# Weight units held in seven first buffers and multiplied split, half of the position transform taken before the projections end, own tokens loaded in four pieces

### Which function is being tuned?

```python
def hybrid_layer(x, norm1_g, w_in, b_gate, rpb, w_fa, w_nb, w_out,
                 norm2_g, w_up, conv_w, conv_b, w_down):
    b, s, _ = x.shape                     # 1, 2048, 1024
    h = rms_norm(x, norm1_g)
    proj = h @ w_in
    u_f, q, k, v, g = jnp.split(proj, [o1, o2, o3, o4], axis=-1)   # 512, 512, 512, 512, 2048
    g = jax.nn.sigmoid(g.reshape(b, s, N_BRANCHES, D_MODEL) + b_gate)
    a_branch = fourier_mix(u_f) @ w_fa    # real part of a 2-D DFT: all positions, 128 channels of a group
    n_branch = neighbourhood_attention(q, k, v, rpb) @ w_nb
    mixed = g[:, :, 0] * a_branch + g[:, :, 1] * n_branch
    x = x + mixed @ w_out
    h2 = rms_norm(x, norm2_g)
    up = depthwise_conv_seq(h2 @ w_up, conv_w, conv_b)
    val, gate = jnp.split(up, 2, axis=-1)
    x = x + (jax.nn.silu(gate) * val) @ w_down
    return x
```

### What does the change do?

- `WHOLE` goes from 19 to 7: units 7 to 18 are split into head and tail like the later ones. The first seven units have seven raw buffers of their own (`w_early` is room in the ring `w`, which is not in use so early).
- `x_own` is loaded in four pieces, the first ahead of unit 0.
- Groups 0 and 1 of the tokens are transformed (`first_tiles`) after units 11 to 15; ScalarE copies these partial sums to `at_f`. Groups 2 and 3 follow after the third query (`last_tiles`), and VectorE adds the parts. `comb` has room for three groups, so group 3 takes the place of group 0.
- VectorE adds the own squares over the 8 tiles before one TensorE product; VectorE scales the gates straight from PSUM, and ScalarE's copies of them go. Half of the transform's tails go to GpSimd.

```diff
-WHOLE = FIRST["q_last"]
+WHOLE = 7
+TAKEN = 3
+PARTS_AFTER = {11: range(0, 4), 12: range(4, 9), 13: range(9, 13), 14: range(13, 15), 15: range(15, 16)}
+JOBS = []
+for _s in range(FIRST["q_last"]):
+    JOBS.append(("unit", _s))
+    JOBS += [("part", _d) for _d in PARTS_AFTER.get(_s, ())]
 RAW, RING = 3, 3
+XC_PIECES = 4
...
+        with ExitStack() as ctx:
+            w_early = alloc(ctx, "w_early", [P, 2 * RING, D])
...
-            comb = alloc(ctx, "comb", [P, NT, CLASSES, D])
+            comb = alloc(ctx, "comb", [P, TAKEN, CLASSES, D])
+            at_f = alloc(ctx, "at_f", [P, DFT_TILES, HALO])
...
-        TOKENS_AFTER = {1: (0, 1), 2: (2, 3), 3: (4, 5), 4: (6,), 5: (7,), 6: (8,), 7: (9, 10), 8: (11,), 9: (12,), 10: (13, 14),
-                        11: (15,)}
-        TABLES_AFTER = 14
-
-
-        SQUARES_AFTER = {0: (3,), 1: (4, 5), 2: (6,), 3: (7,), 4: (8,), 5: (9, 10), 6: (11,), 7: (12,), 8: (13, 14), 9: (15,)}
-        ROOT_AFTER, SCALE_AFTER, SPLIT_AFTER = (0, 3, 6, 9), (1, 4, 7, 10), 14
+        TOKENS_AFTER = {1: (0,), 2: (1, 2), 3: (3, 4), 5: (5,), 6: (6,), 7: (7,), 8: (8,), 10: (9,), 12: (10,), 13: (11,),
+                        14: (12, 13), 15: (14, 15)}
+        TABLES_AFTER = 11
...
+        def job_bank(kind, n):
+            return JOBS.index((kind, n)) % 4
+        def wait_bank(engine, kind, n):
+            before = JOBS.index((kind, n)) - 4
+            if before >= 0:
+                kind, n = JOBS[before]
+                if kind == "part":
+                    engine.wait_ge(part_done, n + 1)
+                elif n < 2 * KD:
+                    engine.wait_ge(gate_lin, n + 1)
+                else:
+                    engine.wait_ge(q_f, 3 * (n - FIRST["q"] + 1))
...
+        def home(s):
+            return s if s < WHOLE else (s - WHOLE) % RAW
+        def loads_of_home(s):
+            return 1 if s < WHOLE else 2 + (s - WHOLE) // RAW
         def source(s):
 
-            return w_raw[:, s % RAW].rearrange("p (k c) -> p k c", c=P)
+            if home(s) < RAW:
+                return w_raw[:, home(s)].rearrange("p (k c) -> p k c", c=P)
+            return w_early[:, {3: 4, 4: 5, 5: 0, 6: 1}[s]].rearrange("p (k c) -> p k c", c=P)
...
             def load_unit(s):
-                if s >= RAW:
-                    if s - RAW < WHOLE:
-                        sp.wait_ge(unit_done, s - RAW + 1)
-                    else:
-                        wait_tail(sp, s - RAW)
-                sp.dma_start(w_raw[:, s % RAW], a["weights"][s]).then_inc(raw_in[s % RAW], 16)
+                if WHOLE <= s < WHOLE + RAW:
+                    sp.wait_ge(unit_done, s - WHOLE + 1)
+                elif s >= WHOLE + RAW:
+                    wait_tail(sp, s - RAW)
+                sp.dma_start(source(s).rearrange("p k c -> p (k c)"), a["weights"][s]).then_inc(raw_in[home(s)], 16)
...
+            sp.dma_start(vecs[:, :], a["vecs"]).then_inc(const_in, 16)
+            load_own(0)
             load_unit(0)
-            sp.dma_start(vecs[:, :], a["vecs"]).then_inc(const_in, 16)
-            for i in range(2):
-                half = slice(i * KD * HALO // 2, (i + 1) * KD * HALO // 2)
-                sp.dma_start(gates[:, half], a["x_own"][:, half]).then_inc(xc_in[i], 16)
+            for i in range(1, XC_PIECES):
+                load_own(i)
...
+            for s in range(WHOLE, FIRST["q_last"] + RING):
+                w_tails(s)
             channel_tails()
-            for s in range(WHOLE, FIRST["nb"]):
+            for d in range(1, DFT_TILES, 2):
+                dft_tail(d)
+            for s in range(FIRST["q_last"] + RING, FIRST["nb"]):
...
+            dve.wait_ge(sq_done, 1)
+            V.tensor_reduce(tmp[:, 0], sq_c.rearrange("p k t -> p t k"), AX.X, ALU.add).then_inc(sumsq_in, 1)
+            dve.wait_ge(hc_head, 1)
+            V.tensor_tensor(hc[:, 1], xg[:, :, :], f32(hc[:, 0]), ALU.subtract).then_inc(hc_tail, 1)
...
             def gate_linear(m):
 
-                dve.wait_ge(gate_raw, m + 1)
-                V.tensor_tensor(gate[:, m], gate[:, m], rstd_c[:, :], ALU.mult).then_inc(gate_lin, 1)
+                dve.wait_ge(unit_done, FIRST["gate"] + m + 1)
+                if m == 0:
+                    dve.wait_ge(xg_done, KD)
+                V.tensor_tensor(gate[:, m], ps[:, job_bank("unit", FIRST["gate"] + m), 0:HALO], rstd_c[:, :],
+                                ALU.mult).then_inc(gate_lin, 1)
...
+                if i >= TAKEN:
+                    dve.wait_ge(part_mm, DFT_TILES)
...
+            def dft_sum(d):
+                m = d % KD
+                dve.wait_ge(dft_mm, d + 1)
+                dve.wait_ge(part_done, d + 1)
+                V.scalar_tensor_tensor(summed(d), classes_out(dft_bank(d)), g1[:, m:m + 1], part_of(d), ALU.mult,
+                                       ALU.add).then_inc(at_sum, 1)
...
+            gate_linear(0)
+            gate_linear(1)
+            gate_linear(2)
+            norm_tile(0)
+            gate_linear(3)
+            fold(0, 0)
+            gate_linear(4)
+            fold(0, 1)
...
+            norm_tile(3)
+            gate_linear(15)
+            fold(3, 0)
+            fold(3, 1)
+            query_tile(0)
+            butterfly(3, 0)
+            query_tile(1)
+            butterfly(3, 1)
+            query_tile(2)
             for d in range(DFT_TILES):
-                dft_tail(d)
-                if d in QUERIES_AFTER:
-                    query_tile(QUERIES_AFTER.index(d))
-            for m in range(len(QUERIES_AFTER), HEADS // 2):
-                query_tile(m)
+                dft_sum(d)
+                if d % 2:
+                    dft_tail(d - 1)
+            query_tile(3)
...
             def head(s):
-                act.wait_ge(raw_in[s % RAW], 16 * (s // RAW + 1))
-                if s >= RING:
-                    act.wait_ge(unit_done, s - RING + 1)
+                act.wait_ge(raw_in[home(s)], 16 * loads_of_home(s))
+                if s > WHOLE:
+                    act.wait_ge(unit_done, max(s - RING + 1, {8: 5, 9: 7}.get(s, 0)))
...
-            def gate_copy(m):
-                act.wait_ge(unit_done, FIRST["gate"] + m + 1)
-                nc.scalar.activation(gate[:, m], ps[:, tile_bank("gate", m), 0:HALO], ACT.Copy).then_inc(gate_raw, 1)
...
+            def part_copy(d):
+                m = d % KD
+                act.wait_ge(part_mm, d + 1)
+                nc.scalar.activation(part_of(d), classes_out(job_bank("part", d)), ACT.Copy,
+                                     scale=g1[:, m:m + 1]).then_inc(part_done, 1)
+            tile_square(0)
+            act.wait_ge(xg_done, KD)
+            nc.scalar.activation(hc[:, 0], xg[:, :, :], ACT.Copy).then_inc(hc_head, 1)
+            tile_square(1)
+            tile_square(2)
+            square_root(N_OWN, tmp[:, 2], tmp[:, 1])
+            tile_square(3)
+            tile_square(4)
+            tile_root(0)
+            scale_tokens(0, 0)
+            scale_tokens(0, 1)
+            tile_square(5)
+            tile_square(6)
+            head(7)
+            tile_square(7)
+            head(8)
+            tile_root(1)
+            tile_square(8)
+            scale_tokens(1, 0)
+            head(9)
+            scale_tokens(1, 1)
+            head(10)
...
+            tile_square(15)
+            part_copy(11)
+            head(16)
+            part_copy(12)
+            head(17)
+            tile_root(3)
+            part_copy(13)
+            part_copy(14)
+            scale_tokens(3, 0)
+            head(18)
+            scale_tokens(3, 1)
+            part_copy(15)
...
+                cs, m = divmod(d, KD)
+                act.wait_ge(at_sum, d + 1)
+                nc.scalar.activation(in_order(at[:, 0, cs, m]), summed(d), ACT.Copy).then_inc(at_head, 1)
...
+            def gate_unit(m):
+                s = FIRST["gate"] + m
+                dst = ps[:, job_bank("unit", s), 0:HALO]
+                wait_bank(pe, "unit", s)
+                if s < WHOLE:
+                    whole(s, dst)
+                    return
+                left = unit(s)
+                if s == WHOLE:
+                    pe.wait_ge(hc_tail, 1)
+                three(dst, left, lambda z, k: hc[:, z, k], range(KD)).then_inc(unit_done, 1)
+            def query(m):
+                s = query_unit(m)
+                left = unit(s)
+                if s < FIRST["q_last"]:
+                    wait_bank(pe, "unit", s)
+                    bank = job_bank("unit", s)
+                else:
+                    pe.wait_ge(part_done, DFT_TILES)
+                    pe.wait_ge(gate_lin, 2 * KD)
+                    pe.wait_ge(q_f, 3 * m)
+                    bank = tile_bank("q", m)
+                three(ps[:, bank, 0:HALO], left, lambda z, k: hc[:, z, k], range(KD)).then_inc(unit_done, 1)
+            def classes(bank, d, tiles):
+                cs, m = divmod(d, KD)
+                for r in range(2):
+                    for n in tiles:
```

(169 more changed lines are left out.)

54 lines of the change are left out of this document (32 added, 22 removed).

### What does the profiler show before the change?

How to read it: one execution, slowest core, us unless ns; L and a number is a source line. 1 busy time by engine, 2 the same in 40 slices (tenths; PEclk the granted TensorE clock), 3 DMA queues, 4 the chain that set the end, 5 groups by cost and what they waited for, 6 DMA issues and landing times.

```text
span 527.4 us, 8769 instructions; the slowest of 8 cores (515.8 to 527.4 us)
## 1 busy us (share of the span) xinstructions
PE 485.7 (92%) x3482; PEld 459.4 (87%) x3482; DVE 264.1 (50%) x588; ACT 266.5 (51%) x463; POOL 245.4 (47%) x116
## 2 busy tenths in 40 slices
PE   2997789999969989999899899899999999999993
PEld 1885678999968979998689898899999999999993
DVE  0476791225486695335774723765555556500034
ACT  3745541322565623224684566566666666633343
POOL 0000001301332522324640777688888888798840
PEclk9999999999987999999999999999999999999997
DMA  8988873206421512102451544465565555566522
GB/s 227 270 248 253 281 274 127 80 1 199 155 81 40 162 40 81 51 30 70 121 140 69 201 156 161 124 200 186 175 197 172 190 186 175 189 199 193 186 72 81
DMA packets 23944, 79.64 MB, mean 151 GB/s; under 512 B 2880, under 2 KB 6368, under 8 KB 23520
## 3 DMA queue, kind: packets, MB, share of 16 engines
q1 hardware_dynamic: 23904, 79.09, 47.0%
HBM read 78.03 MB, written 1.05 MB: 150 GB/s over the span
## 4 chain that ended last, share of the span: by engine, by line
PE 73%; DMA 10%; DVE 8%; ACT 5%; issue 2%; POOL 1%; SPq 1%; DVEq 0%; ACTq 0%
PE psum L1169 41%; PE psum L1468 11%; PE psum L1193 9%; DMA w_raw<-in_weights 8%; PE psum L1230 5%; PE psum L1368 3%; ACT w L909 2%; DMA gates<-in_x_own 2%; PE psum L1358 1%; DVE rt L589 1%; DVE q L662 1%; POOL w L472 1%; PE psum L1204 1%; SPq L446 1%; DVE comb L518 1%
## 5 line engine op out<-in xcount | busy, mean ns | idle before, releaser
L472 POOL TENSOR_TENSOR w<-w_raw,w 128x1024 fp32r<-128x1024 f32 x94 | 225.3, 2400 | 171.9 <-ACT w L909 171.9
L909 ACT ACTIVATE w<-w_raw 128x1024 fp32r<-128x1024 f32 x95 | 100.7, 1061 | 104.4 <-PE psum L1169 55.6
L1169 PE MATMUL psum<-h,w 128*128 128x258 f32 x1056 | 127.1, 282 | 1.5 <-POOL w L472 1.5
L1169 PEld LDWEIGHTS psum<-h,w 128*128 128x128 f32 x1056 | 126.7, 189 | 1.8 <-POOL w L472 1.7
L1193 PE MATMUL psum<-xg,w_raw 128*128 128x258 f32 x304 | 70.0, 390 | 18.5 <-ACT xg L936 10.4
L1193 PEld LDWEIGHTS psum<-xg,w_raw 128*128 128x128 f32 x304 | 58.7, 195 | 29.2 <-issue 20.3
L1468 PE MATMUL psum<-hid,w 128*128 128x256 f32 x528 | 60.9, 277 | 0.8 <-DVE w L508 0.5
L1468 PEld LDWEIGHTS psum<-hid,w 128*128 128x128 f32 x528 | 60.4, 188 | 1.2 <-DVE w L508 0.7
L1169 PE MATMUL psum<-hc,w 128*128 128x258 f32 (+1 forms) x408 | 53.2, 287 | 1.6 <-DVE vT L704 1.6
L1169 PEld LDWEIGHTS psum<-hc,w 128*128 128x128 f32 x408 | 51.0, 189 | 3.0 <-issue 2.4
L837 DVE TENSOR_TENSOR upf<-psum,rstd 128x258 f32<-128x258 f32 x44 | 18.7, 426 | 48.6 <-PE psum L1169 48.3
(11 more groups left out here) (170 smaller groups left out, 594.5 us busy)
## 6 DMA issues: line engine op xcount, KB each, us to landing
w_raw<-in_weights SPq DMA_DIRECT2D x114, 512.0 KB, 3.7
st<-in_x_all SPq DMA_DIRECT2D x16, 512.0 KB, 9.9
bias<-in_bias SPq DMA_DIRECT2D x16, 220.0 KB, 2.7
comb<-in_x_outer SPq DMA_DIRECT2D x1, 1920.0 KB, 9.6
tab<-in_tab SPq DMA_DIRECT2D x1, 1040.0 KB, 9.4
gates<-in_x_own SPq DMA_DIRECT2D x2, 516.0 KB, 8.4
x<-in_x_own SPq DMA_DIRECT2D x1, 1032.0 KB, 4.9
out_y<-y SPq DMA_DIRECT2D x4, 256.0 KB, 2.5
```

The costliest lines, as they stand in the source:

```text
L472: G.tensor_tensor(place(s, 1), source(s), f32(place(s, 0)), ALU.subtract).then_inc(w_tail, 1)
L909: nc.scalar.activation(place(s, 0), source(s), ACT.Copy).then_inc(w_head, 1)
L1169: last = mm(dst, left(x, k), right(z, k), start=start and n == 0 and (x, z) == SPLIT[0], stop=stop and n == len(ks) - 1 and (x, z) == SPLI ...
```

### What were the times without the change?

| | before |
|---|---|
| time, median of 2 runs | 531.87 us (527.25 and 536.49) |
| profiled execution, its own time | 529.58 us |
| span of its slowest core (core 3) | 527.4 us, the cores 515.8 to 527.4 |
| busy: TensorE, its weight load | 485.7 us (92%), 459.4 us (87%) |
| busy: VectorE, ScalarE, GpSimd | 264.1 us (50%), 266.5 us (51%), 245.4 us (47%) |
| moved by DMA | 79.64 MB, mean 151 GB/s |

### Did it help?

Run time went down by 1.3%.

The changed kernel took 528.31 us (median of 43 executions, 517.81 to 568.75), the kernel before 529.76 us (median of 42, 525.65 to 543.17). The comparison that leaves out executions with a disturbed die, which keeps only 4 of the changed kernel's, gives a ratio of 0.9868, 95% interval 0.9824 to 0.9911: 1.3% faster, about 7 us.

What follows compares the result with a forecast made beforehand. The prediction took TensorE to set the pace in the first 120 us; four terms gave up to 20 us, less 5 us taken off, about 15 us kept: 516 us, range 508 to 525 us.

Steps and rivals of the forecast that it cites:

- Split units: In the transform, twelve units change from whole (3.5 us each on TensorE) to split (2.9 us): 7.4 us less.
- Seven buffers: Before the whole units, weights run ahead of TensorE and partial transforms fill remaining gaps: up to 8.1 us less idle time.
- Column sum and four pieces: At the start, 16 column-sum instructions become one product, 3.2 us less; smaller own-token pieces shorten the first unit by 1 to 2 us.
- The 5 us taken off: Deduction: last token group waits for partial transforms and VectorE folds; twelve heads and partial copies join ScalarE's in-order queue.
- the other half of the deduction: In the 5 us deduction: twelve heads and the partial copies join ScalarE's in-order queue.
- Keeping the gain behind the transform: What follows the transform waits for its end, so it keeps about 15 us of the gain.
- The strongest way to the other side: VectorE's and ScalarE's in-order queues stall each other and hold PSUM banks; transform ends some 5 us later, time 537 us.

Runs made afterwards that it cites:

- the last chip: Third occasion, a chip with a high clock: kernel before 536.72 us, changed kernel again 525.18 us, changed kernel with its first 20 us as before 520.25 us.

### Why was the prediction half right?

The prediction was 516 us, 508 to 525 us, faster by over 2% with a chance of 0.69. The kernel is faster, but by 1.3% (interval 0.9 to 1.8%), which of the 529.76 us before leaves about 523 us, near the slow end of the range; the median of all its executions, 528.31 us, lies above it. The direction is right, the gain about half of the 15 us forecast.

The main cause of the outcome has two parts. First, the waits for weights that the seven buffers were to take away, 8.1 us, did not go: between its start and the end of the transform TensorE idled 7.0 us before and 6.9 us after (core 0; 5.6 us of the latter for a unit's weights and for a split unit's tail). The rows put this down to the DMA engines, which were busy for 93.7% of the time even before, and a lower clock behind the longer of these waits cost about 3.4 us more. On core 0 the transform ended 10.8 us earlier (120.0 to 109.2 us): 2.9 us from an earlier start, 7.8 us from less work and 0.1 us from less waiting, where the forecast had up to 20 us before its deduction. At the end of the kernel, cores at full clock gain between 5 and 10 us, depending on which executions are compared. Second, more than half of the cores had a mean clock near 0.93, in the profiled execution because they ran at 0.81 up to about 175 us, and their spans are some 10 us longer than those of the cores at full clock.

**Split units: right.** Twelve units were to save 7.4 us. A whole unit takes 3.49 us on TensorE at full clock and a split one 2.88 us (24 instructions of the chain of waits, granted clock 1.00 in that stretch); twelve differ by 7.3 us.

**Seven buffers: the step that failed.** The idle time for weights, 8.1 us on the profiled core, was to go. It changed its place instead: core 0 idled 7.0 us for weights before, in five waits of at most 2.2 us, and 2.4 us for a raw unit, 3.2 us for a split unit's tail and 1.0 us for the own squares after. Cores differ in this: before, the wait for weights was 3.3 to 8.1 us, and the 8.1 us of the forecast were the most of all eight. Buffers let a transfer start sooner; they didn't make it faster, and the DMA engines were nearly full already. From 5 to 35 us, core 0, before:
```profile
q1 hardware_dynamic: 2198, 8.03, 93.7%
```
and after (packets, MB, share of the 16 engines' time):
```profile
q1 hardware_dynamic: 2651, 8.88, 98.3%
```
From 93.7 to 98.3% there was 0.85 MB to win in 30 us, not two units. The median time from issue to landing of the early weights rose from 5.8 to 18 and 20 us. They queued in the DMA instead of before it. Moving the head (the rounding) of unit 9 ahead in ScalarE's queue points the same way: it then waited 6.38 us for its own transfer. No run has three buffers and the rest of the change, so that the depth alone is worth nothing is read from these rows and not measured; the order of the transfers changed with it.

**A lower clock behind the waits: left out.** On core 0 of the changed kernel two stretches of 5 us after the two longer waits have a lower granted clock:
```profile
30.00:35.00 5.00, 5.00 (x19) 0.77 1.00 311
50.00:55.00 5.00, 5.00 (x34) 0.72 1.03 280
```
The work that falls into them is three whole units and three split ones (chain of waits, start us, us):
```profile
28.17 12.40 PE psum L1351 x48
...
49.52 10.33 PE psum L1327 x72
```
At full clock three whole units take 10.5 us, and the three split ones took 8.86 us on a core with clock 1.00 there: together 3.4 us lost. The other three cores of this execution that stood near full clock show the like in at least one of the two places (their lowest 5 us are at 0.50 to 0.70).

**Column sum and four pieces: right as products, wrong on this path.** They were to bring 3.2 us and 1 to 2 us. TensorE did start at 8.0 instead of 10.9 us (core 0) and did drop 14 instructions. But with the old start (two pieces, eight products) put back alone, at full clock, the last part of the transform started at 95.8 us against 96.9 us in the changed kernel, the cores at full clock ended the transform at 108.8 against 110.4 us in the median, and executions with all cores above 0.96 took 517.9 to 524.6 us against 522.5 us: nothing was lost by it. With the new start TensorE came to the next weights sooner and waited for them. On a chip where half of the cores ran at 0.85 the same edit cost 3.9 us (561.53 against 557.65 us); there the slower TensorE, and less the transfers, sets the time.

**The 5 us taken off: the chain is there, but TensorE waited only 0.3 us for it.** The last token group may only be folded after the partial transforms. On core 0 of the changed kernel these end at 85.7 us, and VectorE's folds (L641, L642) and butterflies (L648, L649) fill the time until the last part of the transform at 96.4 us (chain of waits, start us, us):
```profile
85.80 1.28 DVE comb L641
87.08 1.21 DVE comb L642
...
88.41 1.29 DVE psum L641
89.69 1.19 DVE psum L642
...
95.11 1.22 DVE comb L649
...
96.38 12.79 PE psum L1385 x112
```
TensorE covers nearly all of that with three split units, 8.7 us, and the first two tiles of the second half, 1.8 us, and idles 0.3 us for it. The heads in ScalarE's queue, the other half of the deduction, stand before the 3.2 us wait for a tail; but with that head moved ahead the wait stayed, 1.8 to 3.5 us. So two chains meet here: a TensorE faster in these units alone would have waited for VectorE, while one faster before 85.7 us would have brought both chains forward.

**Keeping the gain behind the transform: mostly.** On cores at full clock the transform ends at 109 to 112 us instead of 115 to 120 us, in the median 6.6 us earlier; the slowest of them gains 9 us. At the end, executions with all cores above 0.96 took 517.8, 520.2 and 522.5 us after and 526.7 to 529.6 us before, 7.5 us between the medians (527.7 and 520.2 us). These are three executions each and not all of one occasion. Taken by occasion, the difference is 5.2 us on the last chip (527.7 against 522.5 us), and 9.8 us in the first comparison (the 30 executions of before under 535 us have a median of 528.8 us, the two of after 519.0 us).

**What the prediction left out: the clock of 0.81.** It took durations at full clock from before. In the changed kernel 200 of 360 core records have a mean clock of 0.91 to 0.94 and 152 one of 0.96 or more. Median spans are 524.4 and 514.2 us: 10.2 us. They come in pairs of neighbouring cores, 100 of 180 pairs. The time is that of the slowest of eight cores, so 43 of 45 executions had at least one core below 0.95, and the other two took 517.8 and 520.2 us. Of before, 12 of 42 executions took over 535 us; on the last chip its executions with a low pair took 536.7 to 539.4 us and those without 526.7 to 529.6 us, so 12 of 42 is a fair estimate of its low ones. That the change makes the low clock more frequent is thus read from frequencies, and on the last chip they don't show it: a low pair or die in 4 of 7 executions before and in 3 of 4 after. Whether the change brings on the low clock stays open. Which part would do it is not settled either: with the old start 4 of 5 executions kept the clock, with the new one 1 of 4, and on the two other occasions the clock was low or high in all kernels alike.

The strongest way to the other side, queues that stall each other and hold banks, did not happen: TensorE's waits for VectorE up to the end of the transform are 1.0 and 0.3 us (core 0).

### What carries over to other kernels?

Before buying buffers for a prefetch, read the DMA share of the stretch: here, at 94%, the deeper queue mostly moved the wait from the issue to the landing, and what TensorE saved ahead of that point came back as idle time. Look at the granted clock behind each wait too, as a wait can cost more than its length. Where two limits lie close together (here transfers until 50 us, later VectorE's last folds), count a saving on TensorE only up to the next one. On eight cores the time is that of the worst core, so compare cores of the same granted clock first, and only then the medians.

### What did the runs show of the hardware?

- The clock of 0.81 lies between TensorE's two levels, 2.4 and 1.2 GHz. On core 2 of the changed kernel it came near 18 us and went between 170 and 180 us while TensorE was busy 10.00 of 10 us. The Trainium skill (TensorE: Matmul & The Clock Gate, Part 1) tells of a peak-current limiter that takes a whole die to 13/16 of the clock. The value agrees, 0.81. The reach does not always: here pairs of cores fell while their neighbours on the die stayed at 0.97 and above. In one execution all four cores of a die did stand at 0.81, and took 564 us.
- How often it comes differs more between chips, or moments, than between kernels: the kernel before took 529.8, 562.8, 570.8 and 536.7 us on four occasions, at clocks from 0.845 to 0.99.
- Two short waits of TensorE, 2.4 us near 26 us and 3.2 us near 47 us on core 0 of the changed kernel, were each followed by a stretch at a lower granted clock (0.77 at 30 to 35 us, 0.72 at 50 to 55 us, a part of each at 1.2 GHz). In the kernel before, on that core, no stretch before 150 us was below 1.00, although it too had waits, in smaller pieces of up to 2.2 us; on its core 6 the stretches from 40 to 50 us stood at 0.89 and 0.77. A wait costs more than its length if the clock falls with it.
